# Reordered products of the v spectra, gate round trips and strip squares, and two splits moved from GpSimd to VectorE

### Which function is being tuned?

```python
def _hyena(u, p):
    u = _dwconv1d(u, p['hy_conv_w'], p['hy_conv_b']).astype(F32)
    x0, x1, v = jnp.split(u, 3, axis=-1)
    v = v * x1
    k = _hyena_kernel(L, *p['hy_filt'])
    n = 2 * L
    y = jnp.fft.irfft(jnp.fft.rfft(v, n=n, axis=1) * jnp.fft.rfft(k, n=n, axis=0)[None],
                      n=n, axis=1)[:, :L]
    ...
def _mlstm_scan(q, k, v, i_pre, f_pre, C0, n0, m0):
    ...
    def step(carry, xs):
        b = jnp.cumsum(lfc, axis=-1)
        dmat = jnp.where(causal, b[..., :, None] - b[..., None, :] + ic[..., None, :], -jnp.inf)
        inter = b + m[..., None]
        m_t = jnp.maximum(inter, jnp.max(dmat, axis=-1))
        ...
        b_end = b[..., -1]
        w_log = b_end[..., None] - b + ic
        m_new = jnp.maximum(b_end + m, jnp.max(w_log, axis=-1))
    ...
```

### What does the change do?

- `multiply` takes the subtraction and addition of the complex product over from `fold`; `fold(1)` comes after sum 4 and no longer after sum 3. A new semaphore `multiplied` releases the load of the next filter spectrum, which is put ahead of the store of the spectrum.
- The two round trips of the gates are issued by ScalarE (the first in block 14, ahead of its silu; the second in block 16), and not by SyncE. VectorE runs the gate parts of item 12 in block 14, ahead of its taps, and those of item 14 in block 15, after its sums.
- ScalarE squares the strip's x in block 16, and not in block 17.
- In key blocks ScalarE copies the odd sums ahead of the round trip and the silu.
- VectorE makes the low parts of the last sines and the last weight unit, after item 13, in GpSimd's place.
- On SyncE `store(15)` comes in item 16 behind the loads of the strip's x and tables, and the store of `new_m` and of the last spectrum move by an item or within it.

```diff
@@ -513,6 +513,7 @@
         folded = ph.sem("folded")
+        multiplied = ph.sem("multiplied_by_kernel_spectrum")
         spectrum_out = ph.sem("spectrum_out")
         step_sem = ph.sem("dve_step")
@@ -765,7 +766,7 @@
                 else:
-                    sp.wait_ge(folded, kt + 1)
+                    sp.wait_ge(multiplied, kt + 1)
                     sp.wait_ge(spec_out[kt % 2], 32)
                     sp.dma_start(ks[:], dram["kt"][kt]).then_inc(k_in, 16)
@@ -784,26 +785,6 @@
                         sp.dma_start(m0[ROWS_OF[d], :], io["state_mlstm_m"][0, 0, d].rearrange("(h o) -> h o", o=1)).then_inc(gate_inputs_in, 16)
-                if n == TURN_GATES + 2:
-                    sp.wait_ge(gate_max, 1)
-                    for d in range(2):
-                        last = (P - 1) * (1 - d)
-                        for i, src in enumerate((g_max, g_b)):
-                            sp.dma_start(dram["chunk_ends"][i, d].rearrange("(p o) -> p o", o=1), src[DIRS[d], last:last + 1])\
-                              .then_inc(gate_out, 16)
-                    sp.wait_ge(gate_out, 16 * ENDS)
-                    for d in range(2):
-                        for i in range(2):
-                            sp.dma_start(ends[ROWS_OF[d], i, :], dram["chunk_ends"][i, d].rearrange("(h c) -> h c", c=NT))\
-                              .then_inc(chunks_in, 16)
-                if n == TURN_GATES + 4:
-                    sp.wait_ge(starts_made, 1)
-                    for d in range(2):
-                        sp.dma_start(dram["chunk_starts"][d].rearrange("(h c) -> h c", c=NT), starts[ROWS_OF[d], :])\
-                          .then_inc(gate_out, 16)
-                    sp.wait_ge(gate_out, 16 * (ENDS + STARTS))
-                    for d in range(2):
-                        sp.dma_start(start[DIRS[d], :], dram["chunk_starts"][d].rearrange("(p o) -> p o", o=1)).then_inc(chunks_in, 16)
 
             def load_constants(e):
@@ -841,34 +822,36 @@
                 if n == 10:
+                    load_spectrum(0)
                     store_spectrum(-1)
-                    load_spectrum(0)
                 gate_transfers(n)
                 if n == 16:
...
                     sp.dma_start(early["consts"][:], io["strip_tables"]).then_inc(back_in, 16)
+                    store(15)
                     sp.wait_ge(spectrum_out, 16 * 4)
                     load_strip_spectrum(sp, mem, dram, 0, back_in)
                     sp.dma_start(early["prompt_spectrum"][:], dram["yp"]).then_inc(back_in, 16)
-                if kind(n) in ("tokens", "k"):
+                if n == 17:
+                    store_spectrum(3)
+                if kind(n) in ("tokens", "k") and n != 15:
                     store(n)
                 if n == 16:
...
                         sp.dma_start(*unit_place(mem, io, i)).then_inc(strip_in, 16)
-                if n == 15:
+                if n == 16:
+                    sp.wait_ge(starts_made, 1)
                     for d in range(2):
                         sp.dma_start(io["new_m"][0, 0, d].rearrange("(h o) -> h o", o=1), after[ROWS_OF[d], NT - 1:NT])\
                           .then_inc(mem["outputs_out"], 16)
-                if n == 17:
-                    store_spectrum(3)
                 if n in (11, 13, 15):
                     kt = (n - 11) // 2
+                    load_spectrum(kt + 1)
                     store_spectrum(kt)
-                    load_spectrum(kt + 1)
             sp.wait_ge(gate_out, 16 * (ENDS + STARTS))
             sp.wait_ge(spectrum_out, 16 * 4)
@@ -912,14 +895,12 @@
                 constants_between(n, 0)
-                if n == 13:
-                    split_constants_lo(4)
                 if kind(n) == "k":
                     pool.wait_ge(silued, count(n, "k"))
...
                     constants_between(n, 2)
-                if n == last_item(u) and u + 2 < len(units):
+                if n == last_item(u) and u + 2 < len(units) - 1:
                     split_unit_lo(u + 2)
                 if not constants_first(n):
@@ -1127,6 +1108,29 @@
 
+            def chunk_ends_across():
+
+                act.wait_ge(gate_max, 1)
+                for d in range(2):
+                    last = (P - 1) * (1 - d)
+                    for i, src in enumerate((g_max, g_b)):
+                        act.dma_start(dram["chunk_ends"][i, d].rearrange("(p o) -> p o", o=1), src[DIRS[d], last:last + 1])\
+                           .then_inc(gate_out, 16)
+                act.wait_ge(gate_out, 16 * ENDS)
+                for d in range(2):
+                    for i in range(2):
+                        act.dma_start(ends[ROWS_OF[d], i, :], dram["chunk_ends"][i, d].rearrange("(h c) -> h c", c=NT))\
+                           .then_inc(chunks_in, 16)
+
+            def chunk_starts_across():
+
+                act.wait_ge(starts_made, 1)
+                for d in range(2):
+                    act.dma_start(dram["chunk_starts"][d].rearrange("(h c) -> h c", c=NT), starts[ROWS_OF[d], :]).then_inc(gate_out, 16)
+                act.wait_ge(gate_out, 16 * (ENDS + STARTS))
+                for d in range(2):
+                    act.dma_start(start[DIRS[d], :], dram["chunk_starts"][d].rearrange("(p o) -> p o", o=1)).then_inc(chunks_in, 16)
+
             def gate_exponents(n):
 
@@ -1151,6 +1155,8 @@
                     convolution(n, 0)
+                    if n == TURN_GATES + 5:
+                        chunk_starts_across()
                 elif items[n][0] == "tokens":
                     convolution(n, 0)
@@ -1164,8 +1170,6 @@
                 if n == len(items) - 1:
-                    act.wait_ge(x_loaded, 16)
-                    nc.scalar.activation(early["squares"][:], early["x_in"][:], ACT.Square).then_inc(x_squared, 1)
                     act.wait_ge(x_sums, 1)
                     nc.scalar.activation(early["root"][:], ps[:, 0, 0:NX], ACT.Sqrt, scale=1.0 / D, bias=mem["eps"][:, 0:1]).then_inc(x_roots, 1)
@@ -1193,12 +1197,18 @@
                     nc.scalar.activation(target(n), product_at(n), ACT.Identity, scale=w[1], bias=bias).then_inc(center_done, 1)
+                    if n == 16:
+                        act.wait_ge(x_loaded, 16)
+                        nc.scalar.activation(early["squares"][:], early["x_in"][:], ACT.Square).then_inc(x_squared, 1)
                     if k == "k":
+                        convolution(n, 2)
+                        if n == TURN_GATES + 3:
+                            chunk_ends_across()
                         act.wait_ge(conved, count(n, *CONV))
                         nc.scalar.activation(stage_of(n), stage_of(n), ACT.Silu).then_inc(silued, 1)
...
                     split_constants_hi(4)
-                if constants_first(n):
+                if constants_first(n) and k != "k":
                     convolution(n, 2)
                 if next_unit is not None:
@@ -1254,6 +1264,7 @@
                 dve.sem_inc(read, 1)
+                dve.sem_inc(multiplied, 1)
                 step.do(tt(v[:, 0], t[:, 0], t[:, 1], ALU.subtract))
                 step.do(tt(v[:, 1], t[:, 2], t[:, 3], ALU.add))
@@ -1278,13 +1289,13 @@
                 step.do(tt(vb, vb, ka, ALU.mult))
-
-            def fold(at_):
-
-                t, x = tiles(at_)
-                va, vb = x[:, 0:4], x[:, 4:8]
+                dve.sem_inc(multiplied, 1)
                 step.do(tt(va, va, t[:, 0:4], ALU.subtract))
                 step.do(tt(vb, vb, t[:, 4:8], ALU.add))
+
+            def fold(at_):
+
+                t, x = tiles(at_)
                 first, second = x[:, 0:8:2], x[:, 1:8:2]
                 step.do(tt(t[:, 0:4], first, second, ALU.add))
@@ -1306,8 +1317,18 @@
                         multiply(j // 2)
-                    if j in (2, 3, 5):
-                        fold({2: 0, 3: 1, 5: 2}[j])
+                    if j in (2, 4, 5):
+                        fold({2: 0, 4: 1, 5: 2}[j])
+
+            def split_last_lo():
+
+                u = len(units) - 1
+                dve.wait_ge(c_hi_done, 5)
+                dve.wait_ge(c_lo_done, 4)
+                tt(constant_lo(4), constant_raw(4), constant_hi(4).bitcast(F32), ALU.subtract).then_inc(c_lo_done, 1)
+                dve.wait_ge(w_hi_done, u)
+                dve.wait_ge(w_lo_done, u - 1)
+                tt(weight_part("lo", u), raw(u), weight_part("hi", u).bitcast(F32), ALU.subtract).then_inc(w_lo_done, 1)
 
             gate = Chain(dve, gate_step)
@@ -1396,8 +1417,13 @@
                         convolution(n, 2)
-                        gate_parts(n)
+                        if n == TURN_GATES:
+                            gate_parts(n)
+                    if n == 13:
+                        split_last_lo()
                     continue
+                if n == TURN_GATES + 3:
+                    gate_parts(TURN_GATES + 1)
                 if n == len(items) - 1:
                     dve.wait_ge(x_roots, 1)
@@ -1420,9 +1446,12 @@
```

(11 more changed lines are left out.)

### What did one profiled run look like?

One profiled execution on the slowest core, in us unless ns is written; L12 is line 12 of the kernel. 1 busy time (PEld: TensorE's weight loads), 2 busy tenths in 40 slices (PEclk: granted clock), 3 DMA queues, 4 the chain that ended last, 5 costly groups with the idle time before them and its releaser, 6 DMA issues. The chain is left out here.

```text
span 725.1 us, 10070 instructions; the slowest of 8 cores (713.1 to 725.1 us)
## 1 busy us (share of the span) xinstructions
PE 642.0 (89%) x4057; PEld 578.8 (80%) x4057; DVE 393.4 (54%) x879; ACT 206.1 (28%) x335; POOL 163.8 (23%) x142
## 2 busy tenths in 40 slices
PE   4698995999999999995866599899977999999996
PEld 1244994867779999995866589899977999999995
DVE  3377647731123333969174723655764688888312
ACT  3355695422122313341001324210022222222001
POOL 2333395720202022303000112825100001111000
PEclk9999998999999999998987798859989899999999
DMA  5999052857921054250236948996125466765750
GB/s 154 317 337 300 1 204 116 258 208 262 318 69 59 1 160 153 95 168 0 66 105 174 289 150 200 308 298 210 59 88 180 146 206 223 225 209 194 255 164 33
DMA packets 74278, 126.25 MB, mean 174 GB/s; under 512 B 5133, under 2 KB 62197, under 8 KB 68599
## 3 DMA queue, kind: packets, MB, share of 16 engines
q1 hardware_dynamic: 73795, 125.56, 54.8%
q10 hardware_dynamic: 436, 0.04, 0.0%
HBM read 110.30 MB, written 15.29 MB: 173 GB/s over the span
## 5 line engine op out<-in xcount | busy, mean ns | idle before, releaser
L2431 PE MATMUL psum<-strip_squares,strip_weights 128*128 128x180 f32 (+1 forms) x896 | 147.0, 328 | 4.3 <-DVE strip_squares L2786 4.2
L2431 PEld LDWEIGHTS psum<-strip_squares,strip_weights 128*128 128x128 f32 x896 | 144.9, 195 | 5.5 <-issue 4.4
L260 PE MATMUL psum<-head_big_hi,w_hi 128*128 128x256 f32 (+3 forms) x386 | 104.3, 337 | 4.6 <-POOL head_big_lo L667 4.6
L2803 DVE SCALAR_TENSOR_TENSOR strip_conv_acc<-psum,par,strip_conv_acc 128x120 f32<-128x120 f32 (+1 forms) x352 | 92.3, 339 | 19.7 <-ACT strip_conv_acc L2637 19.7
L264 PE MATMUL psum<-head_big_hi,w_lo 128*128 128x256 f32 (+3 forms) x386 | 100.5, 328 | 0.0
L262 PE MATMUL psum<-head_big_lo,w_hi 128*128 128x256 f32 (+3 forms) x386 | 100.3, 327 | 0.0
L260 PEld LDWEIGHTS psum<-head_big_hi,w_hi 128*128 128x128 f32 x386 | 68.2, 194 | 17.2 <-issue 12.8
L262 PEld LDWEIGHTS psum<-head_big_lo,w_hi 128*128 128x128 f32 x386 | 67.5, 192 | 4.2
L264 PEld LDWEIGHTS psum<-head_big_hi,w_lo 128*128 128x128 f32 x386 | 67.3, 192 | 4.3
L883 POOL TENSOR_TENSOR w_lo<-w_raw,w_hi 128x2048 fp32r<-128x2048 f32 (+1 forms) x7 | 33.7, 4813 | 103.6 <-ACT w_hi L1091 103.6
L2416 POOL TENSOR_TENSOR strip_gated<-strip_conv_acc 128x144 f32<-128x144 f32 x22 | 10.3, 491 | 157.6 <-DVE strip_conv_acc L2803 157.6
(11 more groups left out here) (361 smaller groups left out, 1055.8 us busy)
## 6 DMA issues: line engine op xcount, KB each, us to landing
strip_weights<-ffn_w_up SPq DMA_DIRECT2D x22, 1024.0 KB, 6.5
later_ada<-ada_w SPq DMA_DIRECT2D x16, 1024.0 KB, 8.9
filt_ada<-ada_w SPq DMA_DIRECT2D x8, 1024.0 KB, 13.7
w_raw<-w_in SPq DMA_DIRECT2D x8, 1024.0 KB, 7.5
strip_weights<-ffn_w_down SPq DMA_DIRECT2D x8, 1024.0 KB, 6.3
strip_weights<-w_in SPq DMA_DIRECT2D x6, 1024.0 KB, 10.7
rownorm_x<-x_sample SPq DMA_DIRECT2D x8, 512.0 KB, 7.3
scratch_kt<-kt_spec SPq DMA_DIRECT2D x4, 1024.0 KB, 4.6
```

The costliest lines, as they stand in the source:

```text
L260: ins = nc.tensor.matmul(out, wh, x_hi(k, i), start=begin, stop=False)
L2431: ins = nc.tensor.matmul(out, weight_block(u, k, j), x_of(k), start=first and k == 0, stop=last and k == n - 1)
L2803: ins = stt(out=out, in0=strip_grid(up_bank(n))[:, r0 + dy:r1 + dy, 1 + dx:1 + dx + OWN_W], scalar=tap_weight(i, loc, t), in1=out, op0=ALU ...
```

### What were the times without the change?

| | |
|---|---|
| time, median of 2 runs (lowest, highest) | 746.79 us (745.24, 748.35) |
| the profiled execution's own time / its span | 727.07 us / 725.1 us |
| spans of the 8 cores | 713.1 to 725.1 us |
| busy share of the span: PE, DVE, ACT, POOL | 89%, 54%, 28%, 23% |
| PE busy, 300 to 360 us / 360 to 400 us (slowest core) | 52.56 of 60 us / 25.63 of 40 us |
| granted clock of PE, 300 to 360 / 360 to 400 / 400 to 440 us | 0.94 / 0.79 / 0.81 |

### What happened to the run time?

Run time went down by 3.7%.

The changed kernel is faster: the ratio of its runs to those of the kernel before is 0.9633, with a 95% interval of 0.961 to 0.9656. Over all runs the medians are 705.74 us (11 runs) and 733.8 us (10 runs). The others took 698.2 to 699.6 us after and 723.7 to 727.4 us before, so the gain is about 26.5 us.

What follows compares the result with a forecast made beforehand. TensorE was taken to set the pace in the head stage's tail, standing still 29.4 us; 20.4 us of waits and some 2 us of clock off 746.8 us gave 724.4 us, predicted as 724 us, range 713 to 740 us.

Steps and rivals of the forecast that it cites:

- The level it started from: Starting time of the kernel before, from which the forecast took its gain: 746.8 - 22.4 = 724.4 us.
- 20.4 us of TensorE's waits go: Tail of the head stage, about 325 to 433 us: of 29.4 us of TensorE waits, 9 us were left.
- The waits of 11.6, 10.2 and 7.6 us: TensorE's stalls in the head stage's tail, for VectorE's combinations of spectrum sums and ScalarE's strip squares; 29.4 us together.
- the clock gives back some 2 us: TensorE's granted clock of 0.79 to 0.80 after the stalls should rise a little, worth some 2 us.
- VectorE's two splits fall into its slack: The splits VectorE makes, some 4 us, were to fall into its own slack.
- the spectra are stored earlier: Spectrum stores, queued behind SyncE's round trip before, leave earlier; 5 of the 10.2 us wait were left.
- ScalarE's wait in the trip delays the next center tap: Round trip on ScalarE: its wait delays the next center tap, so 5 of the 10.2 us stay.
- The forecast's way to the slower side: Trip of about 15 us blocks ScalarE; fully exposed with the second of 8 us: 749 us. Slower had chance 0.04.

### Why was the prediction right in its direction and missed the time?

The main cause of the gain is that SyncE's queue no longer stands in the gates' round trip. Moving the trips to ScalarE, with VectorE's gate parts, ScalarE's odd copies and one small store placed to match, made the kernel before faster by 2.5% (ratio 0.9753, some 18 us); putting only their issue back on SyncE in the changed kernel left 0.4% (0.9961), because VectorE then waited 25.4 us for the store of the second spectrum, which stood in the queue behind the trip. The direction and this mechanism were forecast.

- **The level it started from was the largest miss.** The forecast took 22.4 us off the 746.8 us that two runs had given. Ten runs of the kernel before gave a median of 733.8 us, and the runs that are compared took 723.7 to 727.4 us. The profiled execution of before, 727.07 us, had been there to read and lay 20 us below the two runs. The median of all eleven runs of the changed kernel, 705.7 us, lies 18.7 us below the forecast of 724.4 us: 13.0 us of that is the level. Counted from 733.8 us, the forecast gain would have given 711.4 us, and the other 5.7 us are a gain forecast too small.
- **The gain was 22.4 us forecast and 26.5 us measured** (3.0% and 3.7%), on the runs that are compared.
- **That 20.4 us of TensorE's waits go: close.** The waits of 11.6, 10.2 and 7.6 us became 0, 6.3 and 3.9 us, so 19.2 us went; the forecast had left 0, 5 and 4 us. The nearness of the last two is partly luck: both hang on the reordered products, to which the forecast gave no price, and with these undone they were 2.4 and 0.5 us. Not foreseen was a new wait of 1.1 us, for an addition that was stretched to 3.47 us beside GpSimd. Block 14 was ready for ScalarE 2.1 us later than before, at 337.73 us against 335.66 us; 0.7 us of that was there already at 282 us.
- **That the clock gives back some 2 us: too small, and this is the term that was mis-sized.** Between the reads of block 14 and of block 17 the granted clock rose from 0.81 to 0.92. That stretch was 88.8 us with 29.4 us of waits, 59.4 us of other time; after, it was 64.3 us with 10.2 us, 54.1 us, for the same number of matmuls. So 5.3 us came from TensorE's work itself. From there to its first matmul with the strip's weights TensorE was busy for 10.18 us before, at a granted clock of 0.92, and for 9.56 us after, at 1.00. Together the clock gave back some 6 us where 2 were forecast. The load of the strip's spectrum left SyncE 16.9 us after the read of block 17, and 20.3 us before; TensorE's later wait for it fell from 3.1 to 1.5 us, which the forecast does not have either. The rows of before to size the clock's term from were the granted clocks of 0.76, 0.82, 0.66 and 0.72 in the slices of 15 us that hold one of the four waits or follow it. Such a mean lies between the levels of 1.2 and 2.4 GHz, and the same work takes longer at the lower one: in the kernel before, behind the wait that ended at 343.06 us, the matmuls of 256 columns followed each other every 0.21 us, and from 346.4 us on every 0.12 us.
- **That VectorE's two splits fall into its slack: right, but what they bring was left out.** They took 1.23 and 2.28 us and held up nothing. Given back to GpSimd they cost 0.8% (0.9717 against 0.9633), some 6 us. Beside GpSimd two of VectorE's operations took 3.32 and 5.43 us in place of 1.23 us; that alone cost TensorE nothing at the next sum, but the store of the second spectrum left at 338.24 us on the slowest core, in place of 335.93 us, landed after 15.8 us and held VectorE up for 7.85 us. That it met the chunk ends' writes is read from the times. The Trainium skill (SBUF — State Buffer, section SBUF: two separate sides) has VectorE and GpSimd share one pair of ports under an exclusive lock, for an operation with two SBUF inputs beside a GpSimd operation that reads SBUF. The trace agrees: 5.43 us beside a GpSimd operation of 5.61 us, and 1.23 us without one; it ended 1.09 us after GpSimd's did.
- **That the spectra are stored earlier: right, but the reordered products, which the forecast took along without a price, work against it.** The second spectrum left at 335.93 us in place of 358.37 us, which is the trips' doing. The part of the change that reorders the products moves the complex product's subtraction and addition out of the fold, folds the second spectrum after sum 4 in place of sum 3, and loads the next filter spectrum ahead of the store. With all of it undone the kernel took 686.7 to 689.3 us, ratio 0.9501, 10 us faster than the change as it stands. The store of the second spectrum then left 8.2 us ahead of the core's chunk ends' writes, in place of 4.7 us, and landed after 4.8 us, in place of 9.7 us. What this cost the changed kernel was mostly not the store, for which VectorE waited only 1.74 us, but the writes: from their first issue to the first load it was 18.5 us in place of 14.6 us, the center tap waited for them, and TensorE's wait ahead of the last sum was 6.3 us in place of 2.4 us. The subtraction and addition ahead of block 16's taps put 2.5 us on VectorE and account for 3.4 of TensorE's wait of 3.9 us, which fell to 0.5 us when they were moved back. Moved back alone, though, they brought hardly anything: the ratio was 0.9602 (0.956 to 0.9645) against 0.9633, the store left 3.6 us ahead of the writes, landed after 17.0 us, and the wait ahead of the last sum was 11.8 us. So most of the cost lies in what that run left in, the fold after sum 4 with the load ahead of the store; which of these two it is, and what they cost alone, was not run.
- **That ScalarE's wait in the trip delays the next center tap: right.** On the slowest core it came 25.2 us after that of the block before, and 15.5 us after it where the trip went without DRAM and ScalarE waited for TensorE alone; of these 9.6 us, 5.3 us reached TensorE, whose wait ahead of the last sum fell from 6.3 to 1.0 us. The forecast's way to the slower side, both trips fully exposed, did not come about, since TensorE had a block and a sum to compute meanwhile.

The squares were not put back alone. That their place matters is read from the traces: with only the trips moved TensorE waited 8.0 us for them in the last block, and in the changed kernel that wait is for the taps, 3.9 us.

### What carries over to other kernels?

A queue that waits for a round trip holds everything behind it: look for the large store that stands there and for who needs it two steps later, and put the trip on an engine whose next work is a block away. Undo each part of a change alone, since here one part was worth 18 us and another cost 10 us, and do not add the parts up: with its issue put back in the changed kernel the first cost 24 us. The cost went with a large store that was sent a few us ahead of tiny scattered writes to DRAM, and showed now at the store and now at the writes. Take the starting level from the profiled execution as well as from two runs, and where waits go, price the clock that comes back from the rows behind each wait.

### What did the runs show of the hardware that was not expected?

The chunk ends are 4 writes to DRAM of 36 values of 4 bytes each. From their first issue to the first load that waited for them it took 8.1 to 9.3 us on cores 0, 2, 5 and 7 of the changed kernel, and 17.2 to 18.6 us on cores 1, 3, 4 and 6: one core of each pair is fast and one slow. In the four other profiles with the trip on ScalarE through DRAM one core of every pair was 1.9 to 9.8 us slower than the other, and it was always the one whose writes began later in its own span. With the trip issued by SyncE in the changed kernel it was so too (8.1 to 8.8 us and 14.8 to 16.7 us). In the kernel before, however, all eight cores took 14.6 to 18.7 us, and in three of the four pairs the core that began later was the quicker one. Copied from SBUF to SBUF, the ends held up no core. The two groups of cores drew closer but were not quite gone: over the compared runs the two cores of a pair ended 8 us apart on average, in place of 15 us in the changed kernel and 5 us in the kernel before. That the writes of the two cores hinder each other through something the pair shares fits these numbers; that they go strictly one after the other is not shown, and what is shared was not measured. The Trainium skill (HBM Reference, section Specifications (TRN2)) has the two cores of a pair share one memory domain; the pairing of the slow cores agrees with it, but no run separates the memory from the rest of the path. It also states (DMA: Bandwidth & Descriptors, section Specifications) that transfers under 512 bytes are done by read, modify and write; no run here shows that step.

The large store suffers on the same cores. The second spectrum, 1 MB, landed after 4.6 to 4.8 us on all cores when it left early, with the reordered products undone. In the changed kernel it took 4.9 to 5.0 us on cores 0, 2, 5 and 7 and 8.6 to 9.7 us on the others, and with the splits back on GpSimd 4.2 to 4.3 us on four cores and 12.0 to 15.8 us on the other four. It is the trip through DRAM that slows it: with the chunk ends copied from SBUF to SBUF instead, 4.1 to 4.7 us behind the store (4.4 to 4.7 us in the changed kernel), the store landed after 4.9 to 5.0 us on all eight cores. The lead over the core's own writes does not order the delays, since with only the trips moved a lead of 6.2 to 6.3 us went with 13.8 and 14.5 us on two cores, and on a quick core its own small writes followed just as closely. So the neighbour's writes, already under way, are the likelier cause. With the trip issued by SyncE the store of four cores left only after their own writes had landed, and took 15.3 to 16.0 us, against 8.8 to 11.2 us on their neighbours, which fits; other loads and stores stood beside it there, and the neighbour's writes were not taken away by themselves.
